# Pool's split of the second feed-forward's first six weight units moved behind the last softmax step of the cross-attention

## The diff under test

Pool no longer runs from the output weights straight into the six head units. It first waits for the semaphore of the fifth (last) scaling of the softmax, and only then splits the six units; the sums of squares still come behind them in Pool's order. The same holds in both layers.

```diff
                 pool.wait_ge(h_ready.sem, l * h_ready.per + FFN_H + 8)
-                units(cross + 3, FFN2_AT + HEAD)
+                units(cross + 3, FFN2_AT)
+                pool.wait_ge(E("x.probs").sem, E("x.probs").value(l, NCH + 1))
+                units(FFN2_AT, FFN2_AT + HEAD)
                 squares_sum(2, 0)
                 squares_sum(2, 1, ("cross", 0))
```

## What the kernel has to compute

```python
def cross_attention(x, mem_k, mem_v, w_q, w_o):
    B, T, _ = x.shape
    q = (x @ w_q).reshape(B, T, H_X, HEAD_DIM).astype(F32)
    s = jnp.einsum('bthd,bmhd->bhtm', q, mem_k.astype(F32)) * HEAD_DIM ** -0.5
    p = jax.nn.softmax(s, axis=-1)
    o = jnp.einsum('bhtm,bmhd->bthd', p, mem_v.astype(F32)).reshape(B, T, D_X)
    return o.astype(x.dtype) @ w_o

def encoder_layer(x, pos, mem_k, mem_v, a_past, rec, lw):
    g, b = lw['ln_g'], lw['ln_b']
    x = layer_norm(ALPHA * x + 0.5 * swiglu(x, lw['ffn1_gate'], lw['ffn1_up'], lw['ffn1_down']), g[0], b[0])
    mix, state = parallel_mixer(x, pos, a_past, rec[0], rec[1], rec[2], rec[3], rec[4], rec[5], lw)
    x = layer_norm(ALPHA * x + mix, g[1], b[1])
    x = layer_norm(ALPHA * x + cross_attention(x, mem_k, mem_v, lw['x_wq'], lw['x_wo']), g[2], b[2])
    x = layer_norm(ALPHA * x + 0.5 * swiglu(x, lw['ffn2_gate'], lw['ffn2_up'], lw['ffn2_down']), g[3], b[3])
    return x, state
```

## Where the time went without the edit

| | before |
|---|---|
| time, median of 3 runs | 2569.34 us (2557.79 to 2570.07) |
| profiled execution, its own time | 2575.67 us |
| its span in the profile | 2573.6 us |
| PE busy | 2445.3 us (95%) |
| DVE busy | 1717.8 us (67%) |
| ACT busy | 923.1 us (36%) |
| POOL busy | 1431.1 us (56%) |

### One profiled run, no edit

One profiled execution on the slowest core, in us unless ns is written; L12 is line 12 of the kernel. 1 busy time (PEld: TensorE's weight loads), 2 busy tenths in 40 slices (PEclk: granted clock), 3 DMA queues, 4 the chain that ended last, 5 costly groups with the idle time before them and its releaser, 6 DMA issues. The chain is left out here.

```text
span 2573.6 us, 49640 instructions
## 1 busy us (share of the span) xinstructions
PE 2445.3 (95%) x17586; PEld 2331.5 (91%) x17586; DVE 1717.8 (67%) x2569; ACT 923.1 (36%) x1760; POOL 1431.1 (56%) x1589
## 2 busy tenths in 40 slices
PE   7999999999988899999999999999999879999997
PEld 7999999988777799999999999999787678999997
DVE  6777756653547777777468777558345477777775
ACT  3333314422315633333343333243223166333324
POOL 4656675733238456566836655866231493665564
PEclk9999999989979999999999999999899799999999
DMA  5222221212112122222212222312120130222221
GB/s 188 95 81 98 98 98 57 83 50 74 54 50 73 46 75 91 81 98 98 90 46 102 95 88 79 111 64 75 42 93 28 50 104 15 90 91 90 90 90 54
DMA packets 61114, 204.10 MB, mean 79 GB/s; under 512 B 6808, under 2 KB 13976, under 8 KB 60312
## 3 DMA queue, kind: packets, MB, share of 16 engines
q1 hardware_dynamic: 52288, 184.83, 20.6%
q10 hardware_dynamic: 8664, 17.17, 1.9%
HBM read 195.66 MB, written 7.88 MB: 79 GB/s over the span
## 5 line engine op out<-in xcount | busy, mean ns | idle before, releaser
L2513 POOL TENSOR_TENSOR w<-w_raw,w 128x256 fp32r<-128x256 f32 x360 | 319.8, 914 | 305.2 <-DVE w_0f L1839 271.3
L2496 POOL TENSOR_TENSOR w<-w_raw,w 128x256 fp32r<-128x256 f32 x556 | 477.4, 889 | 11.6
L2489 POOL TENSOR_SCALAR w<-w_raw 128x1024 fp32r<-128x1024 f32 x139 | 152.1, 1095 | 357.0 <-issue 352.5
L494 PE MATMUL pairD<-h_hi,w 128*128 128x288 f32 x1536 | 283.9, 302 | 16.0 <-DVE kw L2259 6.3
L494 PEld LDWEIGHTS pairD<-h_hi,w 128*128 128x128 f32 x1536 | 235.8, 194 | 19.0 <-issue 8.4
L673 PE MATMUL pairB<-tq,w 128*128 128x288 f32 x1728 | 247.4, 295 | 0.0
L1905 DVE TENSOR_TENSOR y<-y,pairD 128x576 f32<-128x576 f32 x256 | 192.1, 750 | 75.2 <-PE pairD L494 73.1
L673 PEld LDWEIGHTS pairB<-tq,w 128*128 128x128 f32 x1728 | 235.9, 188 | 0.0
L2513 POOL TENSOR_TENSOR e<-w_raw,e 128x256 fp32r<-128x256 f32 x72 | 67.3, 957 | 253.0 <-ACT e L1248 253.0
L494 PE MATMUL pairD<-h_hi,d 128*128 128x288 f32 x1152 | 206.1, 295 | 1.2 <-DVE y L1905 1.2
L503 PE MATMUL pairD<-x_hi,w 128*128 128x288 f32 x832 | 175.6, 302 | 24.8 <-DVE w L1746 12.4
(11 more groups left out here) (413 smaller groups left out, 6313.1 us busy)
## 6 DMA issues: line engine op xcount, KB each, us to landing
w_raw<-in_stream SPq DMA_DIRECT2D x348, 512.0 KB, 3.5
out_ak<-pa ACTq DMA_DIRECT2D x2, 1152.0 KB, 4.1
out_y<-y SPq DMA_DIRECT2D x8, 288.0 KB, 2.2
mem_raw<-in_mem ACTq DMA_DIRECT2D x2, 1024.0 KB, 4.8
cst<-in_consts ACTq DMA_DIRECT2D x1, 1740.0 KB, 9.2
tb_dram<-in_rel ACTq DMA_DIRECT2D x2, 768.0 KB
y<-in_x ACTq DMA_DIRECT2D x2, 576.0 KB, 7.1
y<-in_x ACTq DMA_DIRECT2D x1, 1152.0 KB, 11.2
```

What stands on the lines that cost most here:

```text
L494: ins.append(mm(out[0:m, half, 0:n], wt, mv_[:, c:c + n], start=(start and i == 0), stop=(stop and i == 2)))
L2489: pool.tensor_scalar(hi, w_raw[:, j], 1.0, 0.0, ALU.mult, ALU.add).then_inc(unit_hi, 1)
L2496: i_ = pool.tensor_tensor(lo[:, b], w_raw[:, j, b], hi[:, b].bitcast(F32), ALU.subtract)
L2513: i_ = pool.tensor_tensor(lo[:, c], src[:, c], hi[:, c].bitcast(F32), ALU.subtract)
```

## Expected

Pool's order, with the sums of squares behind six late units, was to delay TensorE's statistics: 14 to 15 us lost for both layers, plus 1 to 2 us for the clock, giving 2585 us, range 2574 to 2594.

## Timing with the edit

The kernel now needs 0.77% more time.

The changed kernel takes 2589.34 us (median of 7 runs, 2587.8 to 2596.57) against 2570.07 us (7 runs, 2557.79 to 2576.35): a ratio of 1.0077 with a 95% interval of 1.0051 to 1.0103. It is slower by about 19 us.

What follows compares the result with a forecast made beforehand.

Steps and rivals of the forecast that it cites:

- DVE gains while Pool is silent: Cross-attention softmax steps: without Pool beside them, DVE's scalings give back about 5 us a layer, all on the path.
- the first step: First softmax step of the cross-attention: gives back perhaps 0.5 us, the operations ahead of it some tenths.
- The following two steps: Softmax steps of the cross-attention: two steps give back about 2.2 us each once Pool is out of them.
- Six units behind the last scaling: Pool's head units: six of about 4.0 us, starting near 2125 us, end near 2149, or 2149.5 with contention.
- Seven squares need about 7.2 us more: Pool's sums of squares behind the units: about 7.2 us for seven, even if ScalarE's squares are ready.
- Statistics 7 us later in each layer: TensorE's layer norm statistics: move from 2149.4 to about 2156.7 us, a loss of some 7 us in each layer.
- TensorE's lower clock, 1 to 2 us for both layers: TensorE stands still over 10 us before the statistics and may return at the lower clock: 1 to 2 us allowed.
- The rival of the prediction: Pool's units run faster or sums lag, so statistics still follow squares; 5 us a layer stay, about 2559 us; faster: 0.05.

Runs made afterwards that it cites:

- the first filler run: The changed kernel with 40 matmuls of constants added on TensorE ahead of the layer norm's statistics, Pool's order untouched; 2595.98 us (one run).

## Review

### Why the prediction was right, and which of its terms were off

The main cause of the loss is the order of work on Pool. Pool adds up the squares for the layer norm behind the six weight units, and TensorE turns these sums into the layer norm's statistics. All times here are counted from DVE's copy of the queries, which opens the cross-attention. Held back until the last softmax step, the six units end at 53.5 us where they ended at 28.8 us, while the first squares are ready at 38 us in the second layer. TensorE waits 12.1 and 15.2 us for the sums, and the statistics come at 60.3 and 60.4 us in the two layers, where they came at 52.6 and 53.5. Everything behind them shifts. With three of the four subtractions of each of those six units left out and Pool's wait kept, the statistics came at 48.7 and 48.9 us and the kernel took 2559.56 us against 2571.24 before the change. The wait alone brings no loss; what stands behind it on Pool does.

- **DVE gains while Pool is silent: right, but mis-sized.** The prediction took about 5 us a layer; the last scaling ends 7.2 and 6.9 us earlier. The term that was too small is the first step, put at 0.5 us and some tenths: in the second layer its scaling ends 2.2 us earlier (9.98 against 12.17 us), since its four scalings fell from 2.58 to 1.14 us and the operations ahead of them also sped up, a low part of the input, `x_lo`, from 1.35 to 0.76 us, so that TensorE's projection ended earlier too. The following two steps gave 2.0 and 2.2 us, as forecast, and the fourth another 0.5 us, as TensorE's scores that DVE waits for there took 1.08 us in place of 1.57. The relief is not on the path in its own right any more: it counts only in that Pool, which waits for the last scaling, starts its units earlier.
- **Six units behind the last scaling: the end right, by two errors that cancel.** The forecast has them start at 29.1 us and take 24.5 us, a unit of about 4.0 us and half a microsecond of contention. In the second layer they started at 27.8 us and took 25.8 us, from 2129.26 to 2155.07 us, so both ways end at 53.6 us. The slowest four subtractions took 3.83 us, while DVE made the low part of the attention's result (L2123), and 3.50 and 3.35 us beside DVE's residual sums, against 2.76 us undisturbed. That the place came out to the tenth is luck; that it lies far behind the squares is not.
- **Seven squares need about 7.2 us more: right in size.** From the first addition to the statistics it took 6.86 us, against 7.46 us when they came one by one. The prediction let ScalarE's squares be ready; only two of the eight were, because they have two buffers. ScalarE stood for 16.16 us until Pool's first addition, and then the two engines went in turn. An estimate from Pool's 0.79 us for an undisturbed addition gives 5.5 us for seven that find all squares ready.
- **Statistics 7 us later in each layer: right.** 7.65 and 6.92 us, with the forecast within half a microsecond of the measured place in the second layer.
- **TensorE's lower clock, 1 to 2 us for both layers: somewhat low.** Over the stretch the granted clock was 0.88 and 0.90, against 0.96 and 0.93 before. After the pause the first pair of statistics matmuls took 1.32 us against 0.75, and from the statistics to the feed-forward's first matmul it took 10.0 and 9.6 us against 8.5: 2.5 us for both. With TensorE kept busy by matmuls of constants up to the statistics this part took 8.3 us. This agrees with the Trainium skill (TensorE: Matmul & The Clock Gate, Part 1), by which TensorE's clock falls to half when it idles and returns with activity.

The forecast's sum was 16 us. The stretch from the queries' copy to the second feed-forward's first token sums grew by 9.4 and 8.2 us, 17.6 us together: 14.6 up to the statistics, 2.5 from there to the feed-forward's first matmul and 0.5 behind it. The timing shows 19 us with an interval of 13 to 26 us (0.51% to 1.03% of 2570). The 1.7 us between stretch and timing were not traced and lie inside that interval. A late weight stream can be left out: in both layers Pool's six units ran one after another with no idle time before any of their copies but the first, and behind the stretch nothing was lost. From these token sums to the end of the kernel both need 399.2 us in the second layer, and from the first layer's token sums to those of the next feed-forward it is 404.8 us before and 405.0 us after.

The rival of the prediction, that the sums would still follow the squares and the relief would stay, needed Pool free near 38 us. Two kernels came closer to that. With the shorter units Pool was free at 41.5 us and the kernel took 2559.56 us. With only three of the six units held back it was free at 44 us and the kernel took 2561.35 us (ratio to the 2571.24 us of before 0.9968, interval 0.9941 to 0.9995). With all six units held back only to the third softmax step they end at 45.2 us, ahead of the first square, and the time is that of before (ratio 1.0000, interval 0.9972 to 1.0028): the loss is gone, and so is the gain. Half of the relief goes because the last two steps run beside Pool again; the other 3 us are lost behind them, most of it where TensorE's matmuls of constants ahead of the output rows took 5.16 us instead of 2.69.

### What to carry to other kernels

Before moving work out of another engine's way, look at what stands behind it in the same engine's program order, and compare the moved work's new end with the time at which the input of that next work is ready: here 17 us of idle time stood there, and 26 us of work came in. Moving as much as fits in the idle time (three of the six units) kept part of the gain by the timing, 8 us with an interval of 1 to 15; moving all of it turned a gain of 7 us a layer on DVE into a loss of 8 to 9 us. An engine that is idle on average (Pool is busy for 56% of the span) can still be the one that the path runs through.

### What the runs showed of the hardware

- Pool and DVE do not share evenly. Four scalings of 128x256 out of and into SBUF took 1.14 us alone and 2.55 to 3.46 us beside Pool's weight units, while Pool's four subtractions took 2.78 to 3.06 us beside them against 2.76 to 2.77 alone: here DVE paid nearly all of it. Beside DVE's additions and subtractions of two SBUF tensors both paid: Pool's four subtractions took up to 3.83 us, and DVE's low part of the attention's result 2.15 us against 1.64. DVE's reductions that read PSUM took 1.21 to 1.23 us either way. The Trainium skill (GPSIMD Engine Reference, Specifications) has GpSimd's SBUF interfaces shared with VectorE, with contention for VectorE instructions in a two-port mode or with two SBUF inputs. The rows of DVE's two-input operations agree; which of these conditions the scalings meet, with one tensor and one column of scalars, no run here shows.
- The kernel's time goes with TensorE's granted clock. Over 25 runs of the kernel before, the mean clock of an execution lay between 0.966 (2585.85 us) and 0.979 (2559.01 us). A comparison of single executions could have been off by as much as the effect. The stretch varies less, but it does vary: in eight layers of four kernels whose softmax steps run the same program, the last scaling ended between 27.6 and 29.2 us after the queries' copy.
- A filler matmul of 288 columns in plain f32 is recorded as two, about 0.49 us for the pair (19.56 us for 40). This was the error in the first filler run, whose 40 fillers were meant to take 10 us.
